# Expert gate and up weights read in 8 KB runs per partition, with normalised rows written in permuted columns

### What is the reference?

```python
h = h + hierarchical_moe(rmsnorm(h, g_ffn[i]), w_group_router[i], ..., w_gate[i], w_up[i], w_down[i])
...
gl = xt @ w_grp + b_grp                      # xt (4096, 1024), w_grp (1024, 4)
el = xt @ w_exp_r + b_exp_r                  # w_exp_r (1024, 32)
...
xs = xt[stok]                                # the rows in the order of their experts
a = jax.nn.silu(lax.ragged_dot(xs, w_gate, group_sizes)) * lax.ragged_dot(xs, w_up, group_sizes)
y = lax.ragged_dot(a, w_down, group_sizes) * sg[:, None]   # w_gate, w_up (32, 1024, 512); w_down (32, 512, 1024)
```

### What was edited?

Partition p now holds channels 8p to 8p+7 of the gate and up weights in place of p, p+128, and so on, so that a half of one weight is one run of 8 KB per partition where it was four rows of 2 KB. To match it, `hn` is written with column k*128+p taken from channel 8p+k, by reading `h` and the gain with a stride of eight f32 (32 bytes); the output is written in order. This is done in the mixer and in the attention. The router's weights are loaded with the same order. Down's weights are loaded as before.

```diff
+def by_lane(vec):
+    return vec.rearrange("q (p k) -> q k p", k=KD)
...
-                     A["w_group_router"][layer].rearrange("(k p) n -> p k n", p=P)).then_inc(loaded, 16)
+                     A["w_group_router"][layer].rearrange("(p k) n -> p k n", p=P)).then_inc(loaded, 16)
...
-                     A["w_expert_router"][layer].rearrange("(k p) n -> p k n", p=P)).then_inc(loaded, 16)
+                     A["w_expert_router"][layer].rearrange("(p k) n -> p k n", p=P)).then_inc(loaded, 16)
...
-                    dve.scalar_tensor_tensor(out=hn[:], in0=h1[u][:], scalar=rsh[:, 0:1], in1=g_ffn[:],
+                    dve.scalar_tensor_tensor(out=hn[:].rearrange("q (k p) -> q k p", k=KD), in0=by_lane(h1[u][:]),
+                                             scalar=rsh[:, 0:1], in1=by_lane(g_ffn[:]),
                                              op0=ALU.mult, op1=ALU.mult).then_inc(hn_done, 1)
...
-        halves = "l e (h k p) n -> (l e h) p k n"
-        src = [A[n].rearrange(halves, p=P, k=WCHUNK // w) for n, w in (("w_exp_gate", F), ("w_exp_up", F), ("w_exp_down", D))]
+        in_lanes = [A[n].rearrange("l e (p h k) n -> h (l e) p (k n)", p=P, h=2) for n in ("w_exp_gate", "w_exp_up")]
+        down = A["w_exp_down"].rearrange("l e (h k p) n -> (l e h) p k n", p=P, k=WCHUNK // D)
...
                 part, half = divmod(c, 2)
-                ap = src[part][layer * 2 * NE + 2 * e + half]
-                sp.dma_start(raw[:, c, :].rearrange("p (k n) -> p k n", k=WCHUNK // (D if part == 2 else F)),
-                             ap).then_inc(raw_loaded[c], 16)
+                if part < 2:
+                    sp.dma_start(raw[:, c, :], in_lanes[part][half][layer * NE + e]).then_inc(raw_loaded[c], 16)
+                else:
+                    sp.dma_start(raw[:, c, :].rearrange("p (k n) -> p k n", k=WCHUNK // D),
+                                 down[layer * 2 * NE + 2 * e + half]).then_inc(raw_loaded[c], 16)
...
-                        dve.scalar_tensor_tensor(out=hn[:], in0=h4[u][:], scalar=rs[:, 0:1], in1=g_ffn[:],
+                        dve.scalar_tensor_tensor(out=hn[:].rearrange("q (k p) -> q k p", k=KD), in0=by_lane(h4[u][:]),
+                                                 scalar=rs[:, 0:1], in1=by_lane(g_ffn[:]),
                                                  op0=ALU.mult, op1=ALU.mult).then_inc(hn_done, 1)
```

### What does the profiler show before the change?

One profiled execution on the slowest core, in us unless ns is written; L12 is line 12 of the kernel. 1 busy time (PEld: TensorE's weight loads), 2 busy tenths in 40 slices (PEclk: granted clock), 3 DMA queues, 4 the chain that ended last, 5 costly groups with the idle time before them and its releaser, 6 DMA issues. The chain is left out here.

```text
span 5079.6 us, 90466 instructions
## 1 busy us (share of the span) xinstructions
PE 4638.1 (91%) x29087; PEld 2961.3 (58%) x29509; DVE 2867.1 (56%) x5891; ACT 2023.0 (40%) x2962; POOL 1586.7 (31%) x1163
## 2 busy tenths in 40 slices
PE   7985999999995899999789999986999999997999
PEld 6953677676664344444356666643676767665444
DVE  5774444444444555555488888873444444443666
ACT  6844443343332222222155555534344344331443
POOL 1103443444341111111033333313344344431332
PEclk9997999999998999999899999997999999998999
DMA  7968999998996766666476677757999999885664
GB/s 240 326 222 302 297 324 303 290 319 279 290 297 182 189 185 190 191 190 183 109 173 176 177 176 176 173 181 264 312 316 292 311 287 315 277 285 169 242 231 167
DMA packets 1215417, 1220.12 MB, mean 240 GB/s; under 512 B 878688, under 2 KB 906336, under 8 KB 1215328
## 3 DMA queue, kind: packets, MB, share of 16 engines
q1 hardware_dynamic: 1169248, 1051.21, 68.6%
q0 software_dynamic: 46080, 167.79, 9.5%
HBM read 738.57 MB, written 270.53 MB: 199 GB/s over the span
## 5 line engine op out<-in xcount | busy, mean ns | idle before, releaser
L824 POOL TENSOR_TENSOR ex_w_lo<-ex_raw,ex_w_hi 128x2048 bf16<-128x2048 f32 x192 | 780.7, 4093 | 1160.3 <-ACT ex_w_hi L882 1160.3
L882 ACT ACTIVATE ex_w_hi<-ex_raw 128x2048 bf16<-128x2048 f32 x384 | 707.1, 1900 | 393.0 <-PE ex_ps_y L110 189.2
L986 PE MATMUL ex_ps_gate<-ex_xT,ex_w_hi 128*128 128x0 bf16 x2048 | 570.7, 279 | 169.6 <-DMA ex_xT<-ex_xrow 127.9
L987 PE MATMUL ex_ps_gate<-ex_xT,ex_w_hi 128*128 128x0 bf16 x2048 | 570.7, 279 | 0.0
L988 PE MATMUL ex_ps_gate<-ex_xT,ex_w_lo 128*128 128x0 bf16 x2048 | 570.3, 279 | 0.0
L986 PE MATMUL ex_ps_up<-ex_xT,ex_w_hi 128*128 128x0 bf16 x2048 | 558.2, 273 | 0.0
L987 PE MATMUL ex_ps_up<-ex_xT,ex_w_hi 128*128 128x0 bf16 x2048 | 558.0, 273 | 0.0
L988 PE MATMUL ex_ps_up<-ex_xT,ex_w_lo 128*128 128x0 bf16 x2048 | 558.0, 273 | 0.0
L950 DVE TENSOR_TENSOR ex_aT<-ex_silu,ex_ps_up 128x384 bf16<-128x384 f32 x256 | 141.7, 554 | 717.7 <-PE ex_ps_up L988 535.4
L966 DVE COPY ex_y<-ex_ps_y 128x512 f32 x324 | 224.2, 692 | 566.5 <-PE ex_ps_y L110 512.4
L109 PE MATMUL ex_ps_y<-ex_w_lo,ex_aT 128*128 128x512 bf16 x1296 | 492.1, 380 | 8.5
(11 more groups left out here) (345 smaller groups left out, 9545.4 us busy)
## 6 DMA issues: line engine op xcount, KB each, us to landing
ex_raw<-in_w_exp_gate SPq DMA_DIRECT2D x128, 1024.0 KB, 11.0
ex_raw<-in_w_exp_up SPq DMA_DIRECT2D x128, 1024.0 KB, 12.8
ex_raw<-in_w_exp_down SPq DMA_DIRECT2D x128, 1024.0 KB, 8.1
y_rows<-ex_y SPq DMA_DIRECT2D x162, 512.0 KB
up_rows<-rt_up_out SPq DMA_DIRECT2D x64, 512.0 KB, 2.6
cb_hin<-h_mid SPq DMA_DIRECT2D x64, 512.0 KB, 3.7
cb_up_in<-up_rows SPq DMA_DIRECT2D x64, 512.0 KB, 4.3
mix_x<-in_x SPq DMA_DIRECT2D x32, 512.0 KB, 4.6
```

The lines of the kernel that those rows point to most:

```text
L824: eng.tensor_tensor(w_lo[u][:, w], raw[:, c, :], w_hi[u][:, w], ALU.subtract).then_inc(lo_done, 1)
L882: act.activation(w_hi[u][:, c * WCHUNK:(c + 1) * WCHUNK], raw[:, c, :], ACT.Copy).then_inc(hi_done, 1)
L986: pe.matmul(out, hi, x_hi, start=j == 0, stop=False)
L987: pe.matmul(out, hi, x_lo, start=False, stop=False)
```

### How fast was the old version?

| | |
|---|---|
| median of 3 runs | 5086.2 us (5082.52 to 5093.25) |
| span of the profiled execution | 5079.6 us |
| busy over the span | PE 4638.1, DVE 2867.1, ACT 2023.0, POOL 1586.7 us |
| mixer, 45 to 285 us | PE 234.41, DVE 173.46 of 240 us; DMA share 0.99 |
| experts of layer 0, 600 to 1000 us | PE 387.84, DVE 187.99 of 400 us; DMA share 0.95 |
| attention, 2600 to 3350 us | PE 717.40, DVE 633.87 of 750 us; DMA share 0.70 |
| experts of layer 1, PE's waits for `ex_xT` | 64.3 us in 12 waits, longest 34.9 us |

### Faster or slower?

Change in run time: +0.68%.

The changed kernel takes 5118.5 us (median of four, 5116.5 to 5124.98) against 5084.4 us before: a ratio of 1.0068, with a 95% interval from 1.0056 to 1.0081. It is 34 us slower. The span of the profiled execution grew from 5079.6 to 5115.7 us.

A forecast was written before the change was run, and what follows sets the result against it. The prediction took TensorE to set the end in the experts and VectorE's loop to carry the cost in the mixer. It summed 5086.2 + 22 (mixer) + 5 (attention) - 12 (experts) = 5101 us, range 5060 to 5128 us.

The forecast's parts named there:

- VectorE's price: Writing the normalised row: strided reads add 1.0 to 1.5 us over 1024 elements, making 1.28 us about 2.3 us.
- The mixer's loop: Mixer: about 0.3 us of each 7.64 us step is slack, so 0.7 us shows, times 32 tiles: 22 us slower.
- The step that failed: Mixer: only VectorE's loop with ScalarE and GpSimd was counted; no term was given for TensorE's clock.
- the experts: Experts of both layers: longer weight runs return about a tenth of TensorE's 128 us of waits for transposed rows, 12 us.
- The attention: Attention: VectorE has 116 us idle in 750 us and TensorE leads, so 5 us of the added 32 us show.
- The strongest way to be faster: Strided reads cost nothing and faster weight loads return half the row waits: about 5025 to 5070 us; chance of faster 0.22.

### Why the prediction had the direction right and the size too small

**The main cause.** Slower by 34 us, because VectorE's operation that writes the normalised row, the row operation, took 2.09 us instead of 1.29 us once it read the residual and the gain at a stride of 32 bytes, and in the mixer that operation sits in a loop that had only about 0.2 us of slack per step. About half of the mixer's loss is the longer loop itself, and the other half is TensorE's clock, which fell after the gaps that the longer loop opened. With the change in layer 0 alone the kernel took 5123.9 us (1.0085), in layer 1 alone 5080.9 us (0.9993). The mixer, from its first to its last row operation, grew from 239.6 to 275.5 us; with the strided rows alone and the loads untouched it was 279.4 us, with the loads alone 237.9 us.

**VectorE's price: forecast 1.0 us per row, measured 0.80.** The estimate came from a routing operation that reads two strided operands, 216 ns against 168 and 186 for 32 elements. The sign and the order of size held, and carrying the cost per element from 32 to 1024 elements overshot by a quarter. With one of the two operands packed the row operation still took 2.08 us, so the second strided stream adds nothing to it; a copy that reads the same row of 1024 f32 at the same stride as its only input took 1.10 us. The Trainium skill's page "SBUF — State Buffer", under "Door 1: The DMA port swizzle", says that accesses within one 16-byte line run at full bandwidth and that each access crossing to a new line pays. The trace agrees in kind: with 32 bytes from one f32 to the next, 1024 elements cost 0.80 us more. No run has a stride within 16 bytes.

**The mixer's loop: forecast 0.7 us per step and 22 us in all, measured 0.56 us and 17.4 us.** This was right in kind. VectorE's stretch from the row to the next residual sum, and the way back through ScalarE and GpSimd, took 7.7 us and takes 8.3 us; about 0.24 of the added 0.80 us was slack, where the forecast had 0.3. The 17.4 us are the mixer with TensorE's gap filled, 257.0 us, less the 239.6 us of before, which hold one step of 9.52 us at a low clock.

**The step that failed: TensorE was taken to be untouched.** The forecast looked only at VectorE's loop and put nothing down for TensorE's clock. In the mixer TensorE was busy for 232.5 of 236 us before, and it waited for the transposed row for 2.5 us in 5 waits. The longer loop made that 12.3 us in 17 waits, none above 0.8 us, and the granted clock fell from 0.99 to 0.91, with stretches at 1.2 GHz: 16 products that take 3.70 us at 2.4 GHz took 5.39 us where the granted clock fell to 0.50 on the way, and twelve of 31 steps lasted 9.46 us or more. When three otherwise useless products were put into the gap, the clock was 1.00, every step took 7.94 to 8.43 us, and the mixer shrank from 275.5 to 257.0 us with the row operation still at 2.09 us. So 18.5 us, half of the mixer's loss, was the clock in these two executions; four kernels with the strided row and the gap left open took 18 to 25 us more in the mixer than the filled one. By whole medians the filling gave back 26 of 34 us, and which stage holds the rest is not known. The Trainium skill's page "TensorE: Matmul & The Clock Gate" describes, in "A second HAM failure mode: psum-queue depth-cycling", another kernel where short idle times between groups of products make the clock swing between its two levels. The trace agrees for this mixer, with waits of at most 0.8 us.

**A second step failed: the experts, forecast 12 us back, measured none.** The longer weight runs were to return a tenth of TensorE's waits for the transposed rows. The waits were 127.9 us before and 129.3 after; the experts of layer 0 took 1110.7 us before and 1114.8 after, and those of layer 1 1136.9 and 1136.8. Over all the kernels with the reference's routing in that stretch, layer 0's experts took 1110.7 to 1115.7 us with 2 KB runs and 1114.8 to 1119.3 with 8 KB runs, so if anything they lost some 3 us, too little to tell. Three things in the traces go with it. The DMA engines' share on the queue that carries the weights fell only from 68.6% to 67.6%, and part of that is the longer span (it is 3485 and 3458 us of all 16 engines), though 98304 of 1169248 packets were saved. The Trainium skill's page "DMA: Bandwidth & Descriptors", under "Specifications", puts the size needed for line rate at 512 bytes or more, and the trace agrees, as 2 KB rows had nearly nothing left to win. Then, SyncE itself waits for VectorE's splits to free the buffer before it can issue a load, 448.2 us in layer 0's experts before and 461.0 us after, so a faster transfer mostly meets that wait. And where the path did run through the DMA queues, at the first chunk, what the weights gained the rows lost. SyncE's queue at that point, before:

```profile
404.26 1.94 SPq L831 DMA_DIRECT2D ex_raw<-in_w_exp_gate  x2
...
416.88 15.88 SPq L837 DMA_TRANSPOSE ex_xT<-ex_xrow  x3
...
435.18 0.38 PE L986 MATMUL ex_ps_gate<-ex_xT,ex_w_hi 128*128 128x0 bf16 x1 [36.70 <-DMA ex_xT<-ex_xrow]
```

and after:

```profile
440.37 2.08 SPq L837 DMA_DIRECT2D ex_raw<-in_w_exp_gate  x2
...
457.66 10.43 SPq L845 DMA_TRANSPOSE ex_xT<-ex_xrow  x3
...
470.50 0.38 PE L994 MATMUL ex_ps_gate<-ex_xT,ex_w_hi 128*128 128x0 bf16 x1 [35.89 <-DMA ex_xT<-ex_xrow]
```

The transposes wait for the gathered rows. They began 12.6 us after the first load before and 17.3 us after it now, so the gathers, on their own queue, landed later beside 8 KB packets. The runs bear this out: with the loads alone changed the transposes began 17.5 us after the first load, with the rows alone changed 12.7, and over all eight kernels it is 12.6 to 12.7 us with 2 KB runs in layer 0 and 17.2 to 17.5 with 8 KB runs. From the first load to the first product it is 30.9 to 31.6 us with 2 KB runs and 29.7 to 30.1 with 8 KB runs: about 1.3 us gained.

**The attention: forecast 5 us, measured none.** The row operation takes 0.80 us more there too, 25 us of VectorE in all. VectorE was busy for 633.9 of 750 us in a loop that TensorE leads, and the idle time took it up: from the first to the last row it is 765.9 us before and 763.3 after, and with the change in layer 1 alone 763.4.

**The range and the other side.** The time of 5118.5 us lies inside the range of 5060 to 5128 us, 17 us above the forecast of 5101: the clock adds 18.5 us, the absent return of the loads 12 us, and against these stand 22 - 17.4 = 4.6 us less in the mixer's loop and 5 less in the attention. That makes 20.9 us; of the 3.4 us left, 1.8 are the median before, 5084.4 us where the forecast had 5086.2, and the rest is within the scatter of the runs. That the time fell inside the range is in part luck: the forecast loss was 15 us and the measured one 34, and the clock and the loads alone, 30.5 us, would have put the time at 5131 us, outside the range, if the two smaller errors had not gone the other way. The strongest way to be faster needed strided reads at no cost and a return of half of TensorE's waits; both are refuted by the numbers above. What stays open is why a strided stream costs 0.80 us beside a second input, and how the clock's share divides over single executions.

### What carries over to other kernels?

A layout that makes a DMA's runs longer has to be paid for somewhere: look first whether 2 KB runs cost anything (here a fourfold length moved the queue's share by one point, and at the first chunk held back the transposes behind another queue's gathers by 4.7 us), and then whether the engine that pays is in a loop (free in the attention, 35.9 us in the mixer for the same 0.80 us per tile). Where TensorE is close to full, add to any delay the question what a new gap does to its clock: here gaps of up to 0.8 us cost about as much again as the delay itself, and three spare products in each step took that part away. And in an experiment that breaks a model's values ahead of its router, only the part before the next routing can be compared.

### What did the runs show of the hardware that was not expected?

- TensorE's granted clock fell although it was still busy for 94% of the mixer (222.58 of 236 us) and none of its 17 waits for the transposed row there was longer than 0.8 us. Three products of 128x512 ahead of each wait brought it from 0.91 to 1.00.
- One strided operand costs VectorE as much as two in an operation with two inputs: 2078 and 2086 ns for 1024 elements, against 1285 packed. A copy with the same strided stream as its only input took 1099 ns.
- With weight loads in 8 KB instead of 2 KB runs on one DMA queue, the gathers issued beside them on another queue landed later at the first chunk, and the transposes that wait for them began 17.3 instead of 12.6 us after the first load, while the loads themselves landed 1.3 to 1.9 us sooner.
- A longer VectorE operation stretched an operation of GpSimd that has nothing to do with it. The probabilities in the attention, before and with the change in layer 1 alone:

```profile
L1869 POOL TENSOR_TENSOR att_pr<-att_ex,att_rden x256: 1034/1035/1997, 2515.5 to 3326.7; 128x512 bf16<-128x512 f32 x128
```

```profile
L1882 POOL TENSOR_TENSOR att_pr<-att_ex,att_rden x256: 1034/1035/2822, 2529.3 to 3339.7; 128x512 bf16<-128x512 f32 x128
```

The median stayed at 1035 ns and the longest rose from 1997 to 2822, by 0.83 us, which is about what the row operation had gained. GpSimd's busy time on these 256 operations went from 294.0 to 318.8 us in the changed kernel, that is 24.8 us, or 32 times 0.78. Where the two meet, with the change in layer 1 alone:

```profile
2898.14 2.06 DVE L2031 SCALAR_TENSOR_TENSOR att_hn<-att_h,att_rs,att_g_ffn 128x1024 f32<-128x1024 f32 x1
```

```profile
2898.30 2.81 POOL L1882 TENSOR_TENSOR att_pr<-att_ex,att_rden 128x512 bf16<-128x512 f32 x1 [0.57 <-DVE att_rden L1983]
```

The GpSimd operation starts 0.16 us after VectorE's and ends 0.91 us after it; the next seven on GpSimd take 1.03 or 1.04 us. The Trainium skill's page "SBUF — State Buffer", under "Who interferes with whom", says that a VectorE instruction with two inputs in SBUF contends with a GpSimd instruction that reads SBUF. The trace agrees, one such operation per tile being held up for the added length. GpSimd waited for work for 439.8 of 750 us there before, and the attention grew no longer.
